# A short extra product ahead of each output tile in the 256-column feed-forwards of a three-layer network

## The edit

At T = 256, the first matmul of an output tile is preceded by one with the same stationary operand and the first 8 to 128 columns of the same moving operand, into the same bank, as a group of its own. The real product then starts with `start=True` and overwrites what it wrote. In `up` every tile but those of the first unit has it, in `down` every tile but the first. The number of columns goes through eight values by the tile's number.

```diff
+def part_of_first(nc, out, stationary, moving, n):
+    columns = (8, 16, 24, 40, 48, 64, 88, 128)[n % 8]
+    nc.tensor.matmul(out[:, 0:columns], stationary, moving[:, 0:columns], start=True, stop=True, skip_group_check=True)
...
 # up
                         if together:
                             norm.operand(pe, k)
+                    if k == 0 and T == S and not together:
+                        part_of_first(nc, bank(i), w[0][:, 0, j * P:(j + 1) * P], H[0][:, 0, 0:T], i)
                     mm = product(nc, bank(i)[:, 0:T], [p[:, k, j * P:(j + 1) * P] for p in w],
                                  [p[:, k, 0:T] for p in H], k == 0, k == DT - 1)
...
 # down
                         pe.wait_ge(*lo.at(FFH * h + k + 1 - kept))
+                    if k == 0 and h == 0 and t and T == S:
+                        part_of_first(nc, bank(t), w[0][:, 0, :], u[0][:, 0, 0:T], t)
                     mm = product(nc, bank(t)[:, 0:T], [p[:, k, :] for p in w], [p[:, FFH * h + k, 0:T] for p in u],
                                  h == 0 and k == 0, h == per - 1 and k == FFH - 1)
```

## The computation

```python
# first block
u = causal_dwconv(rmsnorm(x, norm2_g[l]) @ w_up[l], ffn_conv_w[l], ffn_conv_b[l])
u_g, u_v = jnp.split(u, 2, axis=-1)
x = x + (jax.nn.silu(u_g) * u_v) @ w_down[l]

# attention layers
def conv_ffn(h, w_up, conv_w, conv_b, w_down):
    a = h @ w_up
    a = lax.conv_general_dilated(a, conv_w, window_strides=(1,), padding=((CONV_W // 2, CONV_W // 2),),
                                 dimension_numbers=('NWC', 'WIO', 'NWC'),
                                 feature_group_count=a.shape[-1]) + conv_b
    gate, val = jnp.split(a, 2, axis=-1)
    return (jax.nn.silu(gate) * val) @ w_down
```

## The kernel as it stood

| | before |
|---|---|
| time, median of 3 runs | 1664.62 us (1663.6 to 1666.95) |
| profiled execution: its own time | 1667.7 us |
| profiled execution: span | 1665.9 us |
| mean granted TensorE clock | 0.989 |
| TensorE matmul busy | 1607.3 us (96%), 14783 instructions |
| TensorE weight load busy | 1456.1 us (87%) |
| VectorE busy | 1218.1 us (73%) |
| ScalarE busy | 881.7 us (53%) |
| GpSimd busy | 199.7 us (12%) |
| chain that ended last | PE 69%, DVE 22%, ACT 4%, DMA 2%, issue 2% |

### Its profile

How to read it: one execution, slowest core, us unless ns; L and a number is a source line. 1 busy time by engine, 2 the same in 40 slices (tenths; PEclk the granted TensorE clock), 3 DMA queues, 4 the chain that set the end, 5 groups by cost and what they waited for, 6 DMA issues and landing times.

```text
span 1665.9 us, 34532 instructions
## 1 busy us (share of the span) xinstructions
PE 1607.3 (96%) x14783; PEld 1456.1 (87%) x14783; DVE 1218.1 (73%) x2064; ACT 881.7 (53%) x1343; POOL 199.7 (12%) x124
## 2 busy tenths in 40 slices
PE   8999999999999999999988999999999998899999
PEld 7999988898999999998867888888877797699999
DVE  4374599587877886588866788876888778658864
ACT  5445645548546665456775444323433356756653
POOL 4303540000000110100000111101110100041100
PEclk9999999999999999999999999999999999999999
DMA  7655555354455554531202243463345322045544
GB/s 278 254 220 212 215 208 184 152 228 175 141 190 178 189 184 157 181 108 57 73 2 79 100 152 127 144 237 143 146 146 195 133 77 85 19 153 203 195 171 142
DMA packets 41129, 259.67 MB, mean 156 GB/s; under 512 B 4368, under 2 KB 7696, under 8 KB 14480
## 3 DMA queue, kind: packets, MB, share of 16 engines
q1 hardware_dynamic: 40976, 257.46, 43.1%
HBM read 256.39 MB, written 1.05 MB: 155 GB/s over the span
## 4 chain that ended last, share of the span: by engine, by line
PE 69%; DVE 22%; ACT 4%; DMA 2%; issue 2%; DVEq 0%; SPq 0%; ACTq 0%
PE acc_psum L209 21%; PE acc_psum L211 20%; PE acc_psum L210 20%; DVE w_low_sb L174 5%; DVE mod_products L336 3%; DVE ring_sb L336 2%; DVE u_filtered L2079 2%; PE acc_psum L218 2%; DMA ring_sb<-in_w_up 1%; PE acc_psum L2541 1%; PE acc_psum L272 1%; ACT w_high_sb L162 1%; PE acc_psum L2570 1%; ACT norm_rt_sb L2796 1%; DVE norm_sq_sb L734 1%
## 5 line engine op out<-in xcount | busy, mean ns | idle before, releaser
L209 PE MATMUL acc_psum<-h_high_sb,w_high_sb 128*128 128x256 f32 (+1 forms) x2176 | 657.3, 302 | 6.2 <-DVE h_low_sb L498 2.5
L210 PE MATMUL acc_psum<-h_low_sb,w_high_sb 128*128 128x256 f32 (+1 forms) x2176 | 649.4, 298 | 0.0
L211 PE MATMUL acc_psum<-h_high_sb,w_low_sb 128*128 128x256 f32 (+1 forms) x2176 | 649.3, 298 | 0.0
L162 ACT ACTIVATE w_high_sb<-ring_sb 128x1024 fp32r<-128x1024 f32 (+2 forms) x412 | 387.0, 989 | 364.9 <-PE acc_psum L211 215.4
L174 DVE TENSOR_TENSOR w_low_sb<-ring_sb,w_high_sb 128x1024 fp32r<-128x1024 f32 (+1 forms) x358 | 390.9, 1134 | 107.4 <-ACT w_high_sb L162 97.7
L209 PEld LDWEIGHTS acc_psum<-h_high_sb,w_high_sb 128*128 128x128 f32 x2176 | 412.8, 190 | 33.9 <-issue 13.7
L210 PEld LDWEIGHTS acc_psum<-h_low_sb,w_high_sb 128*128 128x128 f32 x2176 | 410.5, 189 | 15.6 <-issue 0.5
L211 PEld LDWEIGHTS acc_psum<-h_high_sb,w_low_sb 128*128 128x128 f32 x2176 | 410.2, 189 | 15.0
L174 POOL TENSOR_TENSOR w_low_sb<-ring_sb,w_high_sb 128x1024 fp32r<-128x1024 f32 x54 | 132.0, 2468 | 670.0 <-ACT w_high_sb L162 670.0
L2079 DVE SCALAR_TENSOR_TENSOR u_filtered<-acc_psum,par_sb,u_filtered 128x255 f32<-128x255 f32 (+2 forms) x264 | 150.6, 570 | 48.5 <-ACT u_filtered L2216 29.6
L209 PE MATMUL acc_psum<-u_high,w_high_sb 128*128 128x256 f32 (+1 forms) x528 | 167.6, 318 | 5.0 <-DVE w_low_sb L174 3.1
(11 more groups left out here) (310 smaller groups left out, 1884.2 us busy)
## 6 DMA issues: line engine op xcount, KB each, us to landing
ring_sb<-in_w_in SPq DMA_DIRECT2D x68, 1024.0 KB, 6.5
ring_sb<-in_w_up SPq DMA_DIRECT2D x66, 1024.0 KB, 4.8
ring_sb<-in_w_down SPq DMA_DIRECT2D x48, 704.0 KB, 4.2
ring_sb<-in_w_ada SPq DMA_DIRECT2D x24, 1024.0 KB, 4.8
ring_sb<-in_w_ada_rows SPq DMA_DIRECT2D x24, 1024.0 KB, 4.8
ring_sb<-in_w_out SPq DMA_DIRECT2D x12, 1024.0 KB, 4.8
ring_sb<-in_w_br_hg SPq DMA_DIRECT2D x4, 1024.0 KB, 6.8
ring_sb<-in_w_br_ml SPq DMA_DIRECT2D x4, 1024.0 KB, 4.9
```

Source lines behind the costliest of these rows:

```text
L162: self.nc.scalar.activation(self.high[:, self.shifted(c, g, piece)], self.ring[:, c % RING, piece], ACT.Copy)\
L209: nc.tensor.matmul(out, sh, mh, start=start, stop=False)
L210: nc.tensor.matmul(out, sh, ml, start=False, stop=False)
L211: return nc.tensor.matmul(out, sl, mh, start=False, stop=stop)
```

## Forecast, written ahead of the run

TensorE was taken to bound the up and down products of both 256-column feed-forwards. 1664.6 us + 7.4 us for 98 short products - 2 us for a faster rhythm = 1670 us, range 1656 to 1677 us.

## Measured

Run time went up by 1.0%.

The kernel with the change took 1681.10 us (median of 7 runs, 1677.96 to 1683.18), the kernel before 1664.67 us (median of 7 runs, 1662.97 to 1674.15). The ratio is 1.010, with a 95% interval from 1.008 to 1.012: slower by 16.4 us (13 to 20 us). The profiled execution took 1683.18 us, its span 1681.4 us, against 1665.9 us before; the mean granted clock was 0.993 against 0.989.

What follows compares the result with a forecast made beforehand.

Steps and rivals of the forecast that it cites:

- both terms of the sum: In both feed-forwards' up and down stages: 7.4 us added for 98 short products, 2 us taken off for the rhythm.
- That TensorE is the limit and what is added is paid for: In both 256-column feed-forwards TensorE is busy all 12 us of the stretches, so 98 added products cost time; nothing is removed.
- The price of a short product: Ahead of 42 up and 7 down tiles per feed-forward: exposed weight load, 75 ns each, 7.4 us, bounds 3.5 and 11.6.
- The midpoint: 75 ns for each short product, midway between a load of at least some 36 ns and a whole slot of 118 ns.
- The rhythm: Odd products may shift matmuls between 117.8 ns (first feed-forward) and 113.3 ns (last); 2 us off if faster is more frequent.
- The strongest case named for the other side: In the first feed-forward, odd products end the slow rhythm for good, gaining 7 us; kernel 1655 us; chance of faster 0.26.

## Afterwards

### Why the prediction was wrong: both terms of the sum were too small

The change adds 98 short matmuls (8 to 128 columns), each ahead of an output tile (24 matmuls of 256 columns in an up stage, 66 in a down stage). The prediction was 1670 us, in a range from 1656 to 1677 us; 1681.1 us was measured, +16.4 us (13 to 20 us).

**The main cause.** Behind each short matmul a full weight load lies open, 0.110 to 0.118 us each: 49 x 0.110 + 49 x 0.118 = 11.2 us. The other part, some 3.4 of the 14.6 us by which the four stages grew in the two traces, is a change of rhythm. TensorE's matmuls of 256 columns follow each other at one of two distances, 113.3 ns (fast) or 117.8 ns (slow), and keep it over many tiles; each short matmul can change it, and with the change about three tiles in four were slow.

**That TensorE is the limit and what is added is paid for: right.** It was busy for all 12 us of the stretches read in both up stages, before and after, at full granted clock, and the four stages that were touched took 14.6 of the 15.5 us by which the spans differ. Least was paid in the first feed-forward's down stage, where TensorE waits 0.6 us for weights before and after: seven short matmuls, and only +0.18 us, part of it given back by more fast distances (48% against 30%).

**The price of a short product: the mechanism right, the size wrong.** That a weight load cannot hide behind few columns was the right idea. It was put at 75 ns, midway between 36 ns, read from the difference of two load records, and a whole slot of 118 ns. The distance from the last matmul of a tile to the second of the next was 0.345 us where two ordinary ones are 0.227 or 0.236 us, thus 0.110 to 0.118 us, the same at 8 columns and at 128. The midpoint had no ground: the records of loads overlap with their neighbours (188 ns long in a stream whose matmuls start every 113 to 118 ns), and their difference, 27 ns for 96 columns, does not give the load's time; lying open, the same 96 columns cost 80 ns. This step lost about 4 us.

That it is the load behind the short product, and nothing fixed for each matmul, was shown by making loads narrow. With 32 instead of 128 stationary columns in the short product, the distance stayed at 0.34 us, so its own load is hidden behind the full matmul ahead. With two such narrow products in a row it grew by 0.03 us only (0.342 to 0.373 us), with two full ones by 0.11 us (to 0.452 us). The second one's load is open in both, and costs by its width. The Trainium skill, "TensorE: Matmul & The Clock Gate", section "LDWEIGHTS (loading the stationary operand)", says that a load takes its number of columns divided by 1.2 in nanoseconds, whatever the contraction; worked out from that, 128 columns are an estimated 107 ns and 32 an estimated 27 ns. By that rule the traces agree: 0.11 and 0.03 us. From 8 to 128 columns of the moving part cost nothing of their own. With all 256 the extra product took what every other matmul takes, 0.118 us in the slow rhythm, and the kernel 1677.4 us, +12 us (7 to 17), not the +25 us that 0.44 ns for each further column on top of the change would bring.

**The rhythm: seen, but put in with the wrong sign.** The prediction read that the same matmul stands every 117.8 ns in the first feed-forward and every 113.3 ns in the last, said that an odd product may shift the stream from one to the other, took it that both stages might end midway, and took off 2 us. The shift is real. With only two extra products in each up stage the first feed-forward ran at the fast rhythm up to the first of them and at the slow one from there on, for 32 tiles. (That kernel took +5.3 us, 2.2 to 8.5, where the four products themselves cost 0.4 us; how much of it they brought is not shown, as its last feed-forward was slow ahead of its first short matmul.) But the stages did not end midway: with the change 27% of the distances in the first up stage and 21% in the last were fast. The first had been wholly slow in the trace of before, so it could only gain, and did, 1.1 us; the last had been wholly fast, and lost 3.3 us in its up and 1.7 us in its down stage. Instead of -2 us the two traces have +3.4 us. The range had the same gap: its top, 1677 us, is about the upper price of the 98 products (1664.6 + 11.6 us), with nothing for a fast stage that turns slow.

**What was taken for a property of the stages was one draw.** In a kernel whose first feed-forward was left as it was, that stage's up products ran wholly in the fast rhythm, 114.4 instead of 118.8 us, with the same instructions. So the +3.4 us belongs to the two traces; what the rhythm added to the medians was not measured apart. In 24 further runs the kernel before took from 1657.95 to 1673.17 us. A draw for each stage would spread the time in this way, but the rhythm of those runs was not recorded, and the mean granted clock goes with a part of it: the six runs at 0.991 or 0.992 took 1663.2 to 1673.2 us, the six at 0.995 or 0.996 took 1659.4 to 1664.5 us. At one clock, 0.994, eight runs still lie between 1658.0 and 1668.4 us, so the clock is not all. In the eight traces of this case, tile 2 of the first feed-forward's up products, ahead of which nothing was changed, starts anywhere from 515.6 to 521.9 us. The strongest case named for the other side, that odd products make the stream fast for good, did not come with the change, but it does exist: with two 8-column products ahead of each tile instead of one, 95 to 100% of both up stages ran fast, and the kernel with 98 products more took 1683.0 us in one run, about what it took with the change.

**What stays open.** Why a tile comes out fast or slow. One short product ahead of each tile gave one fast tile in three or four, one with narrow weights every second, two in a row nearly all. One of 256 columns changed nothing: over 85 of them the rhythm stayed slow and over nine it stayed fast. The order of fast and slow tiles is regular (every fourth fast in the last up stage, the same in two executions; a pattern of 16 tiles in the first), so it is not chance once the disturbances are regular, and as tiles behind 8 and 48 columns were fast in the last up stage and slow in the first, the width alone does not decide it. A real wait can change the rhythm too: with the 256-column products the last up stage was slow, TensorE then waited 0.6 us for weights in the first down tile, and the rest of the down stage ran fast. What sets the rhythm of an undisturbed stage was not tried.

### What to carry to other kernels

A small matmul in a dense stream costs the weight load of the one behind it (0.11 us for 128 stationary columns here, at 8 moving columns as at 128): price it by what stands behind it, from the distance between starts and not from the lengths of records. Where a profile shows the same instruction at two distances in two stages, take it as two states of the stream that one odd instruction can exchange, and whose value in a single trace may be a draw; a change that puts an interruption into every tile then moves the whole stage, and its effect on the rhythm has to be measured, stage by stage, apart from its own price. Where the kernel's time itself scatters, as here by 15 us in 24 runs, compare the granted clocks of the runs, and traces stage by stage with the count of matmuls in equal windows, before believing a difference of half a per cent.

### What the runs showed of the hardware

A stream of 256-column matmuls, each with its own full weight load, stands at either 113.3 or 117.8 ns, both at a granted clock of 1.00. With 512 columns in the middle layer (kernel before) the distance is 226 ns, twice the fast value:

```profile
1129.96 0.39 PE L209 MATMUL acc_psum<-h_high_sb,w_high_sb 128*128 128x512 f32 x1
...
1131.77 0.39 PE L211 MATMUL acc_psum<-h_high_sb,w_low_sb 128*128 128x512 f32 x1
```

That is 1.81 us for eight. So the fast rhythm goes by the columns, 0.44 ns each at 256 and at 512, and the slow one adds 4.4 ns to each matmul at 256. The Trainium skill, "TensorE: Matmul & The Clock Gate", section "Back-to-back issue gap", has N / 2.4 + 2.5 ns for an isolated gap, an estimated 109 ns at 256 columns and 216 ns at 512; here it was 113.3 or 117.8 and 226 ns, and the measurement decides. The rhythm holds over tiles and over waits that are already met (over the 1,008 matmuls of an up stage without a change), and in the kernel with two extra products in each up stage it went from fast to slow at exactly one 48-column product.
